# The second matrix of four perceptrons: seven quarter products for all four pairs of feature groups, where one pair's worth was plain before

## What was changed

All eight groups now go through pairs: 0 and 1, 2 and 3, 4 and 5, 6 and 7 (`PAIRS = G // 2`). `back` and all that served it (`plain_part`, `first_u`, `last_u`, `sum_tile`) is gone. The first pair needs only group 1 and 2 behind group 0, so PE's order is `hidden_first`, `hidden(1)`, `hidden(2)`, `pair(0)`, and so on; the last pair comes behind `hidden(7)` alone. The blocks of w1 and w2 are packed in another order in memory, and the raw weights' slots and loads follow. The last product of the last pair is signalled in two halves, each added to the residual by `sum_last`; `row_summed` says which sum each tile of the next stage waits for.

```diff
-    PAIRS = (G - 2) // 2
+    PAIRS = G // 2
+    last = PAIRS - 1
...
+    def pair_banks(q, m):
+        if m == 3:
+            return (0, 2) if q == 0 else (2, 3)
+        return (6, 7) if m in (1, 5) else (4, 5)
...
+            row_summed = lambda k: sum_taken.at(SUMS - 2 + max(0, k // 2 - 1))
...
-                last_u(1)
-                last_u(0)
-                c.make_hi(act, b0 + 4 * G - 2, BW)
-                c.make_hi(act, b0 + 4 * G - 1, BW)
-                for n in range(2):
...
+                if b0 + 4 * G < len(c.blocks):
+                    c.make_hi(act, b0 + 4 * G, c.blocks[b0 + 4 * G][2])
+                if ahead:
+                    ahead.wait_combined(act)
+                    for k in range(Ahead.EARLY):
+                        act.wait_ge(sum_taken.sem, row_summed(k))
+                        ahead.hi_part(act, k)
...
+                def sum_last(b):
+                    h = c.hT[:, 4 + 2 * b:6 + 2 * b, FIRST]
+                    dve.wait_ge(sum_taken.sem, sum_taken.at(STEPS * last + 4))
+                    dve.wait_ge(c.tile_done.sem, done["m", last, STEPS - 1] - 1 + b)
+                    dve.tensor_tensor(h, h, pair_product(last, STEPS - 1)[:, b, :, :], ALU.subtract).then_inc(sum_taken.sem, 1)
...
+                    else:
+                        pair_part(q, 0)
+                        mix_pair_sum(q)
+                        corner(even, 2)
+                        last_corner(even)
+                        pair_part(q, 1)
+                        mix_tokens(q, 2)
+                        sum_pair(q, 0)
+                        operand_part(q, 2)
+                        pair_part(q, 2)
+                        mix_pair_column(q)
...
+                for k in range(4):
+                    if ahead:
+                        ahead.lo_part(dve, k)
+                    if ending and k:
+                        ending.add(dve, k)
+                for b in range(2):
+                    sum_last(b)
+                    for k in (4 + 2 * b, 5 + 2 * b):
+                        if ahead and k < Ahead.EARLY:
+                            ahead.lo_part(dve, k)
+                        if ending and k < KD - 1:
+                            ending.add(dve, k)
...
                 hidden_first()
-                hidden(1)
-                for n in (2, 3):
-                    back(n, u_hi[1], u_lo[1], 4)
                 for q in range(PAIRS):
-                    hidden(2 * q + 2)
-                    hidden(2 * q + 3)
+                    hidden(2 * q + 1)
+                    if q < last:
+                        hidden(2 * q + 2)
                     pair(q)
-                for n in (4, 5):
-                    back(n, u_hi[0], u_lo[0], 6)
```

More of the change, by code:

```diff
@@ L264, in __init__ @@
         self.tiles_end = []
-        self.turns = [stage_blocks[-2][0] for name, stage_blocks in self.where.items() if name.startswith("mlp")]
         self.loaded = 0
@@ L346, in slot @@
     def slot(self, b):
-        return (b + sum(b >= turn for turn in self.turns)) % SPLIT
+        return b % SPLIT
     def part(self, made, b, width):
@@ L1242, in mlp @@
     take(("w", 1), 1)
-    for s in range(STEPS):
-        take(("h", 1, s), (0, 0, 1, 1, 0, 1, 1)[s], ((0, 1, 0, 1, 0, 0, 1)[s],))
-    take(("w", 2), 0)
-    take(("w", 3), 1)
     for q in range(PAIRS):
@@ L1267, in mlp @@
         made[part] = main, counts[main]
-    assert total == 4 + 7 * (G - 1) + 8 + 7 * PAIRS + 8 and counts[1] == len(blocks)
-    last = PAIRS - 1
-    c.tiles_end += [tile0] * (len(blocks) - 4) + [done["m", last, 5], done["m", last, 6], done["w", 4], done["w", 5]]
-    raw_slot = {}
-    for n in range(8):
-        raw_slot[n] = n % 4
-    keep = {"a21": 2, "a11": 3, "a12": 1, "a22": 0}
-    raw_slot[w1_block(2)], raw_slot[w1_block(2) + 1], raw_slot[w1_block(3)], raw_slot[w1_block(3) + 1] = 2, 3, 1, 0
@@ L1290, in mlp @@
+    assert sorted(loads) == [*range(len(blocks))]
     with c.memory() as sb:
```

467 lines of the change are left out of this document (190 added, 277 removed).

## The computation

```python
def squared_relu_mlp(h, w1, w2):
    return jnp.square(jax.nn.relu(h @ w1)) @ w2
...
        h = h + squared_relu_mlp(rms_norm(h, norm_mlp_w[layer]), mlp_w1[layer], mlp_w2[layer])
```

## The kernel as it stood

| | |
|---|---|
| time, median of 3 runs | 3356.71 us (3355.43 to 3361.37) |
| profiled execution: its own time, its span | 3356.69 us, 3354.9 us |
| PE, DVE, ACT, POOL busy | 3216.9 (96%), 2312.9 (69%), 1577.5 (47%), 241.1 us (7%) |
| from the start of `hidden(1)` to the end of `back(5)`, four perceptrons together | 1215.11 us |
| DMA | 360.63 MB, mean 107 GB/s |

### Its profile

The page is one execution under the profiler, slowest core; times in us unless marked ns, Lnnn a source line. Parts: engine busy times, 40 slices in busy tenths (PEclk is TensorE's granted clock), DMA queues, the critical chain, the costliest instruction groups (busy, mean ns, idle before and its releaser), DMA issues. The chain is left out here.

```text
span 3354.9 us, 61029 instructions
## 1 busy us (share of the span) xinstructions
PE 3216.9 (96%) x25970; PEld 2867.4 (85%) x25970; DVE 2312.9 (69%) x3028; ACT 1577.5 (47%) x2392; POOL 241.1 (7%) x314
## 2 busy tenths in 40 slices
PE   8899999999999899999998989999999999999998
PEld 6788898899977599899987879899988767989997
DVE  5636685788844776678877468578872555857887
ACT  5323344555433744545544144555542575545553
POOL 0210000000000000000000200000000252000000
PEclk9899999999999899999999899999999999999999
DMA  3002232466531031456622023256641101325662
GB/s 153 26 7 105 86 119 80 121 168 175 151 118 62 36 129 76 118 148 177 167 99 70 3 89 139 70 141 173 176 161 63 39 2 70 133 81 140 175 175 78
DMA packets 59642, 360.63 MB, mean 107 GB/s; under 512 B 7347, under 2 KB 8115, under 8 KB 22764
## 3 DMA queue, kind: packets, MB, share of 16 engines
q1 hardware_dynamic: 43820, 287.51, 23.7%
q0 software_dynamic: 15552, 69.21, 11.4%
HBM read 354.58 MB, written 2.12 MB: 106 GB/s over the span
## 5 line engine op out<-in xcount | busy, mean ns | idle before, releaser
L368 DVE TENSOR_TENSOR w_lo<-w_raw,w_hi 128x2048 fp32r<-128x2048 f32 (+1 forms) x137 | 311.6, 2275 | 195.3 <-ACT w_hi L360 195.0
L1969 PE MATMUL ps<-mlp_u_hi,w_hi 128*128 128x256 f32 x1344 | 376.3, 280 | 8.9 <-DVE w_lo L1679 8.9
L1970 PE MATMUL ps<-mlp_u_hi,w_lo 128*128 128x256 f32 x1344 | 374.5, 279 | 0.0
L1971 PE MATMUL ps<-mlp_u_lo,w_hi 128*128 128x256 f32 x1344 | 374.4, 279 | 0.0
L1673 DVE TENSOR_TENSOR w_lo<-w_raw,w_hi 128x1024 fp32r<-128x1024 f32 x196 | 236.5, 1222 | 82.3 <-ACT w_hi L1510 82.1
L1510 ACT ACTIVATE w_hi<-w_raw 128x1024 fp32r<-128x1024 f32 x196 | 202.8, 1053 | 167.7 <-PE ps L1949 63.5
L360 ACT ACTIVATE w_hi<-w_raw 128x2048 fp32r<-128x2048 f32 (+1 forms) x137 | 259.8, 1896 | 42.5 <-PE ps L1971 19.7
L1969 PEld LDWEIGHTS ps<-mlp_u_hi,w_hi 128*128 128x128 f32 x1344 | 253.9, 189 | 11.7 <-DVE w_lo L1679 11.1
L1927 PE MATMUL ps<-a_x_hi,w_hi 128*128 128x256 f32 x896 | 251.2, 280 | 3.3 <-DVE w_lo L1673 2.4
L1970 PEld LDWEIGHTS ps<-mlp_u_hi,w_lo 128*128 128x128 f32 x1344 | 253.9, 189 | 0.0
L1971 PEld LDWEIGHTS ps<-mlp_u_lo,w_hi 128*128 128x128 f32 x1344 | 253.6, 189 | 0.0
(11 more groups left out here) (671 smaller groups left out, 8995.4 us busy)
## 6 DMA issues: line engine op xcount, KB each, us to landing
w_raw<-in_weights SPq DMA_DIRECT2D x255, 1024.0 KB, 4.8
w_raw<-in_weights POOLq DMA_DIRECT2D x84, 512.0 KB, 5.8
w_raw<-in_weights POOLq DMA_DIRECT2D x24, 1024.0 KB, 8.9
x_mem<-in_mem SPq DMA_DIRECT2D x4, 1024.0 KB, 4.8
hT<-in_x SPq DMA_DIRECT2D x1, 2048.0 KB, 9.2
d_bias<-bias_rows SPq DMA_DIRECT2D x1, 2048.0 KB, 8.6
n_w<-in_cmp_w SPq DMA_DIRECT2D x1, 2048.0 KB, 7.4
out_h<-hT SPq DMA_DIRECT2D x8, 256.0 KB
```

Source lines behind the costliest of these rows:

```text
L368: dve.tensor_tensor(self.part(self.wlo, b, width), self.raw[b % RAW][:, 0:width], self.part(self.whi, b, width).bitcast(F32), ALU.subtract) \
L1969: pe.matmul(out, whi[:, k, cols], hi[:, k, :], start=opens and i % 2 == 0 and k == 0, stop=False, skip_group_check=True)
L1970: pe.matmul(out, wlo[:, k, cols], hi[:, k, :], start=False, stop=False, skip_group_check=True)
L1971: mm = pe.matmul(out, whi[:, k, cols], lo[:, k, :], start=False, stop=k == 3, skip_group_check=True)
```

## On the chip

About level: a run takes 0.47% more time than it did.

The changed kernel took 3372.1 us (median of 4 runs, 3366.27 to 3373.54), the kernel before 3356.07 in the same measurement (4 runs, 3353.64 to 3361.37): a ratio of 1.0047, 95% interval 1.0032 to 1.0062. It is slower by some 16 us. A second measurement, with 6 runs of it, gave the same 1.0047 (1.0033 to 1.0062). Forecast were 3368 us, 3349 to 3382, with 0.53 on slower. The profiled execution took 3370.88 us, with a span of 3369.0.

The account below looks back on a forecast made before the run. PE's own work and a few waits were taken to bound the kernel. Perceptrons -6.4, hand-overs +14.5 and clock +3 gave +11 us on 3356.69: 3368 us, range 3349 to 3382.

Parts of the forecast that it names:

- Fewer matmuls: Per perceptron, four plain blocks (43.7 us) give way to one pair (39.2 us): 4.5 us gained, bounds 4.3 and 4.8.
- The wait in the last pair: PE's 2.1 us wait for the last product's weights mostly goes in each perceptron: 2.0 us gained, bounds 1.5 and 2.1.
- The start: In hidden(1) and hidden(2), PE waits for late copies and a corner: 1.9 us lost per perceptron, bounds 0 and 3.5.
- The last pair: DVE's fuller queue delays the third and fourth products' weights: 3.0 us lost per perceptron, bounds 1.0 and 4.7.
- The DMA of the upper bound: In the last pair, POOL's big adding DMA holds up hidden(7)'s two small ones by 1.7 us; upper bound 4.7.
- The hand-over: Behind each perceptron, residual sums and splits come later: three times 4.0 plus 2.5, 14.5 us lost, bounds 8.5 and 17.
- The clock: New PE waits drop the clock to 1.2 GHz: two falls net at 1.6 us each, 3 us lost, bounds 0 and 9.
- Sum: Whole kernel: perceptrons -6.4, hand-overs +14.5, clock +3, together +11 us, giving 3368 us.
- A gain: Rival: DVE and ACT run ahead at the start and last pair, hand-over costs only its first tile: 3339 us, chance 0.20.
- DMA-led: Rival, with throttling: upper bounds of start, last pair and clock apply through adding DMAs: up to 3387 us, chance 0.10.

Follow-up runs that it names:

- The fillers: Changed kernel plus eight useless matmuls ahead of each last pair's fourth product and of the sums in three hand-overs; ratio 1.0019 to the kernel before.
- the second order of the start: Changed kernel with group 2's first low part ahead of operand 0, its weight mix ahead of the token mix, operand 1 later; ratio 1.0041 to the kernel before.

## Looking back

### Why the prediction was right

The direction and the size came as forecast (11 us forecast, 16 measured), and the places and causes of the waits were right. But three terms were off by some us each (the clock, the last pair, the groups between the pairs), and the last two cancelled in part, which was luck. By its steps:

**Fewer matmuls** (4.5 us gained each). Right. The pairs other than the last took 38.57 to 39.62 us, mean 39.05 over the twelve, where 39.2 was taken. There is a gain that I had not counted: the groups between the pairs are shorter, 39.78 for `hidden(5, 6)` and 19.04 for `hidden(7)` in mlp0, where `hidden(6, 7)` had 40.38. All groups of the four perceptrons together take 562.4 us against 562.3 before, though the start lost some 7 us; so the others gave as much back. That DVE's order before these groups did it is argued, not tried.

**The wait in the last pair** (2.0 gained). Right: at the last product PE waits 0.2 us in mlp0 (the window shows it as one of six waits of 3.6 us), where it waited 2.1.

**The start** (1.9 lost, the two groups 42 to 43 us). Right in its size: 42.30, 41.93, 42.41 and 42.55 us. (The terms of its walk, 0.4 and 1.3, give 1.7.) PE's waits of mlp0 there are 0.66, 0.45 and 1.12 us, at the fifth and seventh product of `hidden(1)` and the third of `hidden(2)`, each at the place and with the releaser of the walk, and cost 2.7 us with the signals where it had 0.9, 0.6 and 1.3. But its reason was only the first of several. The walk named the copy and the corner that stand too late in the queue; with these moved ahead the same 2 us stood at low parts of weights, and with those ahead at the next one. Walking a queue gives the wait, not what removes it.

**The last pair** (3.0 lost). Right in its cause, a little low in its size, with 0.7 us forecast at the third product and 2.3 at the fourth. Measured in mlp0: 0.44 and 2.08 us, and 0.45 at the second, which was not forecast. Where no fall lies in it the pair takes 43.07 us, 4.0 over the mean of the others. The forecast's reason, the order of DVE's queue, was shown for half of it by the reordering, which took the pair to 41.0 us. The DMA of the upper bound did not show.

**The hand-over** (14.5 lost). Right to tenths in its place: `sums` at L + 15.36, 20.35 and 15.60 us, where mlp0's was forecast at 15.4; before they came at 11.44, 16.43 and 11.44, so 3.9, 3.9 and 4.2 us for the forecast's 4.0; the last addition of the final norm at L + 4.6 for 4.9. Both the reordering of VectorE and the later place of the sums took it back, so it was this wait. One step was wrong: not everything behind `sums` hangs on it. Behind mlp0 the next wait, for the load of `d_lam`, is 1.1 us shorter than in the trace before, and its fall is gone, so that 2.9 us are left.

**The clock** (3 lost, bounds 0 and 9). The term was too low; by how much is open. The fillers gave back some 9 us, but with them went a fall that the kernel before has too. The traces say less. In the first 45 us behind the ends of mlp0, mlp1 and mlp2 the kernel before has 1.2 GHz for 6.8 us in all, and so has its run with fillers in the last pair. The six executions that wait 2.0 to 2.4 us at all three `sums` have 13.7 to 17.1 us there, 15.4 in the mean. The difference, 8.5 us, is worth 4 us at 1.6 for each 3.4. From the first `hidden(1)` on, the trace has 116 us at 1.2 GHz, where it had 91 before; the second execution of the changed kernel has 105, so one trace alone does not size it. Two steps went wrong. The chance of a fall was taken as one in two at every wait alike, from two last pairs (of the four in that trace, one has a fall). In the executions that keep these waits and have no fillers at them, a fall stands behind 18 of 19 waits of 2.0 to 2.4 us at `sums` (seven executions), but behind 8 of 24 waits of 1.9 to 2.1 us at the fourth product (six executions). And the price was taken as 1.6 us each, where behind mlp1 the fall is twice as long (0.63 in 9 us against 0.81), and the next tile takes 8.38 us instead of 5.55.

The page of the Trainium skill that the prediction names, "TensorE: Matmul & The Clock Gate", section "A second HAM failure mode: psum-queue depth-cycling", tells of a kernel in which short idle times of PE between groups of matmuls throttle it again and again. Taken strictly, as the prediction did, that makes every new wait cost, 3374 us in all. At the hand-overs the traces agree (18 of 19), in the last pairs they do not (8 of 24).

**Sum.** Perceptrons: forecast -6.4, measured -7.9 with three falls in them against one before, and -10.7 in the second execution, which has none. Here two errors cancelled in part: the last pairs cost some 4 us more than forecast, the groups beside them gave some 7 us that the forecast did not have. Hand-overs by the places of the sums and the tail: 3.9 + 3.9 + 4.2 + 3.2 = 15.2 for 14.5, less the 1.1 behind mlp0. The clock outside the perceptrons and the tail: 13.7 us more at 1.2 GHz, at 1.6 for each 3.4 some 6.4 us. With the -1.1 at the start that is 11.5 of the spans' 14.1 us; the other 2.6 lie behind mlp1, and no run says what they are.

**The rivals.** *A gain* needed start, last pair and hand-over to stay under 4.8 us; they did not. But its mechanism was not far off: 3339 us had been worked out for queues that are ahead, and with the queues reordered the same change gives 0.9967, about 3346 against this baseline. *DMA-led* did not show in the last pair. In one place, the second order of the start, the adding DMAs took 7.3 us instead of 5.3 and 5.6, and there a part of the wait may be theirs.

### What to carry over

When a block with slack is replaced by a denser one, what lay beside it (sums, splits, the next stage's preparation) is the price: walk the queues past the end of the block to the first thing that waits there. A wait of the array must be priced with the clock behind it, here 1.6 to 2.8 us where it fell, and cheap fillers tell the two apart. Count the falls of the kernel before in the same stretch as well, and follow a delay to the next wait: here, behind mlp0, the fall at `sums` stood in place of one at the next load, and 2.9 us were left of 5.5. A change that loses by such waits may gain once the queues are put in the order in which the array wants things; but test it, since in one of three places here the wait only moved.
